# A recurrent stage: values centred while they are turned to tokens, and inverse roots by logarithm and exponential

### Which function is being tuned?

```python
LNX_EPS = 1e-5 * RWKV_HEAD
kk = heads(k * k_k)
kk = kk / jnp.maximum(jnp.sqrt(jnp.sum(kk * kk, axis=-1, keepdims=True)), 1e-12)
# S_t = S_{t-1} diag(decay_t) + (S_{t-1} a_t) b_t^T + v_t k_t^T ;  y_t = S_t r_t
y = rwkv7_recurrence(rh, dh, kh, vh, -kk, kk * ah)
mu = jnp.mean(y, axis=-1, keepdims=True)
var = jnp.mean(jnp.square(y - mu), axis=-1, keepdims=True)
y = ((y - mu) * lax.rsqrt(var + LNX_EPS)).reshape(B, S, D)
y = y * lnx_w + lnx_b
bonus = jnp.sum(rh * kh * r_k, axis=-1, keepdims=True) * vh
out = ((y + bonus.reshape(B, S, D)) * g) @ w_o
```

### Which lines change?

The values are multiplied by (identity minus 1/64 of `bones`) as they are turned to tokens, so that the output of the recurrence has mean zero in each head; the mean of the output and its subtraction are gone, and the output's square is taken by ScalarE straight from PSUM. Inverse roots are exp(-0.5 ln(x)): the logarithms of lengths and spreads stand together at level 1, the exponentials of the lengths stand before the decays at level 2, those of the spreads at level 4. The floor on the length becomes a ceiling on its inverse, and the four reciprocals are gone. The high and low parts of the output two turns back are written later in the turn. The bonus still takes the values as they were.

```diff
@@
             return 2 * j + s + 1
+        def logged(j, s):
+
+            return 4 * j + s + 1
+
+        def rooted(j, s):
+
+            return 4 * j + s + 3
+
         def rw_begin(eng):
             phase_done(eng, "rw_v")
@@
                         pool.wait_ge(sem(f"spilled{(M0['rw_v'] + s) % 2}"), 16 * 17)
                     pool.dma_start(RW_S[s]["v"], spill_ap[2, 2 * j + s]).then_inc(sem(f"rw_v{s}"), 16)
+            def centring():
+                pool.memset(tiny[:], 1e-30)
+                pool.tensor_scalar(kge[:], bones[:], -1.0 / 64, None, ALU.mult).then_inc(*once("rw_ctr0"))
+                pool.wait_ge(*after("rw_ctr0"))
+                pool.tensor_tensor(kge[:], kge[:], ident[:], ALU.add).then_inc(*once("rw_ctr"))
+
             def clear_u():
                 for s in range(2):
                     o = pool.memset(RW_C[s]["U"], 0.0)
@@
                     pool.wait_ge(sem("rw_kk0"), pv(j, s))
                     pool.tensor_tensor(t["in"][:, 1, :], t["in"][:, 1, :], t["t"], ALU.mult).then_inc(sem("rw_k1"), 1)
-            def floor(j):
+            def ceiling(j):
                 for s in range(2):
                     t = RW_T[s]
-                    pool.wait_ge(sem("rw_nrm"), pv(j, s))
-                    pool.tensor_scalar(t["sq"], t["sq"], 1e-12, None, ALU.max).then_inc(sem("rw_max"), 1)
+                    pool.wait_ge(sem("rw_nrm"), rooted(j, s))
+                    pool.tensor_scalar(t["sq"], t["sq"], 1e12, None, ALU.min).then_inc(sem("rw_max"), 1)
             def decayed(j):
                 for s in range(2):
@@
                     for b in range(2):
                         pool.wait_ge(sem(f"spilled{b}"), 16 * 16)
                     load(0)
+                    centring()
                     clear_u()
                     pool.wait_ge(sem("masks"), 1)
                     reset_t(0)
                 if t == 3:
                     keys(0)
                 if t == 5:
-                    floor(0)
+                    ceiling(0)
                 if t == 6:
                     decayed(0)
                 if t == 8:
@@
                     keys(j)
                 mask(i, "RB", ALU.is_ge)
                 if i < LAST:
-                    floor(j)
+                    ceiling(j)
                 mask(i, "RK", ALU.is_ge)
                 if i < LAST:
                     load_values(j)
@@
                     act.wait_ge(sem("rw_kk0"), pv(j, s))
                     act.activation(t["sq"], t["kk"], ACT.Square).then_inc(sem("rw_sq"), 1)
+            def length_logs(j):
+                for s in range(2):
+                    act.wait_ge(sem("rw_ss"), pv(j, s))
+                    act.activation(RW_T[s]["sq"], early(j, s)[0], ACT.Ln, bias=tiny[:, 0:1]).then_inc(sem("rw_nrm"), 1)
+
             def lengths(j):
                 for s in range(2):
-                    act.wait_ge(sem("rw_ss"), pv(j, s))
-                    act.activation(RW_T[s]["sq"], early(j, s)[0], ACT.Sqrt).then_inc(sem("rw_nrm"), 1)
+                    act.wait_ge(sem("rw_nrm"), logged(j, s))
+                    act.activation(RW_T[s]["sq"], RW_T[s]["sq"], ACT.Exp, scale=-0.5).then_inc(sem("rw_nrm"), 1)
             def decays(j, s):
                 t, s1 = RW_T[s], RW_S[s]["s1"][j % 2]
@@
                     if i > 1:
                         act.wait_ge(sem("rw_out"), pv(i - 2, s))
                     act.activation(RW_C[s]["y"][i % 2], ps[s][:, 0:S], ACT.Copy).then_inc(sem("rw_yc"), 1)
+                    if i:
+                        act.wait_ge(sem("rw_val"), pv(i - 1, s))
+                    act.activation(RW_C[s]["ysq"], ps[s][:, 0:S], ACT.Square).then_inc(sem("rw_ysq"), 1)
+
+            def spread_logs(i):
+                for s in range(2):
+                    act.wait_ge(sem("rw_var"), pv(i, s))
+                    act.activation(RW_C[s]["ysq"], q[3 * s][:, S:2 * S], ACT.Ln, scale=1.0 / 64, bias=eps_ln[:, 0:1])\
+                       .then_inc(sem("rw_sd"), 1)
             def spreads(i):
                 for s in range(2):
-                    act.wait_ge(sem("rw_var"), pv(i, s))
-                    act.activation(RW_C[s]["ysq"], q[3 * s][:, S:2 * S], ACT.Sqrt, scale=1.0 / 64, bias=eps_ln[:, 0:1])\
-                       .then_inc(sem("rw_sd"), 1)
+                    act.wait_ge(sem("rw_sd"), logged(i, s))
+                    act.activation(RW_C[s]["ysq"], RW_C[s]["ysq"], ACT.Exp, scale=-0.5).then_inc(sem("rw_sd"), 1)
             def high(i):
                 for s in range(2):
@@
                     gates(0)
                     squares(0)
                 if t == 5:
+                    length_logs(0)
                     lengths(0)
                     for s in range(2):
                         decays(0, s)
@@
                             rw_begin(act)
                         taken(i, "AK")
                         if i < LAST:
-                            lengths(j)
+                            length_logs(j)
                         if i:
-                            spreads(fin)
+                            spread_logs(fin)
                     elif lv == 2:
                         taken(i, "RB")
-                        if i > 1:
-                            high(i - 2)
                         if i < LAST:
+                            lengths(j)
                             decays(j, 0)
                     elif lv == 3:
                         taken(i, "RK")
@@
                             decays(j, 1)
                     elif lv == 4:
                         taken(i, "tok")
+                        if i:
+                            spreads(fin)
                         for s in range(2):
                             act.wait_ge(sem("rw_tt"), pv(i, s))
                             act.activation(RW_C[s]["T5"][0:64], corner(3 * s), ACT.Copy).then_inc(sem("rw_tc"), 1)
@@
                                 lower(j, s)
                         if i:
                             split_high(act, UP0 + fin + 4)
+                        if i > 1:
+                            high(i - 2)
             outputs(LAST)
             high(LAST - 1)
+            spread_logs(LAST)
             spreads(LAST)
             high(LAST)
             split_high(act, UP0 + LAST + 4)
@@
                 flat = lambda w: w[slot][:, :, :].rearrange("p k n -> p (k n)")
                 if j == 0:
                     pe.wait_ge(sem("w_lo"), UP0 + 1)
-                pe.wait_ge(sem("rw_sd"), pv(j, s))
+                pe.wait_ge(sem("rw_sd"), logged(j, s))
                 o = q[3 * s][:, 0:S]
                 for k in range(2):
                     c = slice(512 + 256 * k + P * s, 512 + 256 * k + P * s + P)
@@
                 for s in range(2):
                     pe.wait_ge(sem("rw_sq"), pv(j, s))
                     if j > 1:
-                        pe.wait_ge(sem("rw_yd"), pv(j - 2, s))
+                        pe.wait_ge(sem("rw_ysq"), pv(j - 2, s))
                     pe.matmul(early(j, s)[0], bones[:], RW_T[s]["sq"], start=True, stop=True).then_inc(sem("rw_ss"), 1)
             def bonus(j):
                 for s in range(2):
                     pe.wait_ge(sem("rw_rk"), pv(j, s))
-                    pe.wait_ge(sem("rw_nrm"), pv(j, s))
+                    pe.wait_ge(sem("rw_nrm"), logged(j, s))
                     pe.matmul(early(j, s)[1], bones[:], RW_T[s]["t"], start=True, stop=True).then_inc(sem("rw_bs"), 1)
-
-            def means(i):
-                for s in range(2):
-                    pe.wait_ge(sem("rw_yc"), pv(i, s))
-                    pe.matmul(ps[s][:, 0:S], bones[:], RW_C[s]["y"][i % 2], start=True, stop=True).then_inc(sem("rw_mu"), 1)
             def spreads(i):
                 for s in range(2):
@@
                     d = RW_S[s]
                     pe.wait_ge(sem("rw_taken"), part(i, s, "RK"))
                     pe.wait_ge(sem(f"rw_v{s}"), 16 * i + 16)
-                    for x, src in enumerate((d["bt"][:, 0:P], d["kt"][:, 0:P], d["v"][:, 0:P], d["v"][:, P:S])):
-                        mm = pe.transpose(q[3 * s + 2][:, P * x:P * x + P], src, ident[:])
+                    for x, src in enumerate((d["bt"][:, 0:P], d["kt"][:, 0:P])):
+                        pe.transpose(q[3 * s + 2][:, P * x:P * x + P], src, ident[:])
+                    if i == 0 and s == 0:
+                        pe.wait_ge(*after("rw_ctr"))
+                    for x in range(2):
+                        mm = pe.matmul(q[3 * s + 2][:, P * (2 + x):P * (3 + x)], d["v"][:, P * x:P * x + P], kge[:], start=True, stop=True)
                     mm.then_inc(sem("rw_part"), 1)
             def last_rows(i):
@@
                     if i < LAST:
                         pe.wait_ge(sem("rw_bon"), pv(i + 1, s))
                     else:
-                        pe.wait_ge(sem("rw_yd"), pv(i - 1, s))
+                        pe.wait_ge(sem("rw_ysq"), pv(i - 1, s))
                     for h in range(2):
                         o = ps[s][rng(h), 0:P]
```

(54 more changed lines are left out.)

### What did one profiled run look like?

The page is one execution under the profiler, slowest core; times in us unless marked ns, Lnnn a source line. Parts: engine busy times, 40 slices in busy tenths (PEclk is TensorE's granted clock), DMA queues, the critical chain, the costliest instruction groups (busy, mean ns, idle before and its releaser), DMA issues.

```text
span 3271.1 us, 65053 instructions
## 1 busy us (share of the span) xinstructions
PE 3153.8 (96%) x23138; PEld 2728.7 (83%) x23138; DVE 2283.9 (70%) x3397; ACT 1504.8 (46%) x2119; POOL 363.7 (11%) x539
## 2 busy tenths in 40 slices
PE   7999999889999999999999999999999999999998
PEld 6887878777887887888888888888888888888887
DVE  6657756588877888776766767776667767666675
ACT  5543434466645665443444434444444434444343
POOL 2001013020033442200000000200002000000002
PEclk9999989989999999999999999999999999999999
DMA  6554446456762111666666666677446666666664
GB/s 196 161 155 115 132 131 175 136 144 177 212 197 78 39 35 32 180 185 188 186 188 183 186 186 188 174 187 187 143 118 185 180 192 185 189 189 186 183 184 142
DMA packets 1001280, 524.23 MB, mean 160 GB/s; under 512 B 25750, under 2 KB 996396, under 8 KB 1000620
## 3 DMA queue, kind: packets, MB, share of 16 engines
q1 hardware_dynamic: 995756, 507.99, 55.1%
q0 software_dynamic: 4560, 13.05, 1.2%
q10 hardware_dynamic: 816, 1.11, 0.1%
HBM read 513.69 MB, written 8.39 MB: 160 GB/s over the span
## 4 chain that ended last, share of the span: by engine, by line
PE 82%; DVE 8%; issue 4%; ACT 4%; POOL 1%; DMA 0%; ACTq 0%; DVEq 0%; POOLq 0%; SPq 0%
PE proj L304 49%; PE proj L306 25%; DVE w_low L259 1%; ACT w_high L272 1%; DVE g L316 1%; PE side L2319 1%; PE side L840 1%; DVE w_low L275 1%; ACT w_high L253 0%; PE side L2300 0%; PE side L548 0%; DVE g L2766 0%; DVE g L2770 0%; PE side L2432 0%; ACT a_scratch L1703 0%
## 5 line engine op out<-in xcount | busy, mean ns | idle before, releaser
L304 PE MATMUL proj<-b_pair,w_high 128*128 128x512 f32 x3872 | 1384.8, 402 | 24.5 <-DVE b_pair L1110 9.5
L304 PE MATMUL proj<-a_pair,w_high 128*128 128x512 f32 x3664 | 1297.1, 399 | 37.1 <-DVE a_pair L1757 10.2
L275 DVE TENSOR_TENSOR w_low<-w_raw,w_high 128x1024 fp32r<-128x1024 f32 x688 | 837.2, 1225 | 404.2 <-ACT w_high L272 401.5
L306 PE MATMUL proj<-b_pair,w_low 128*128 128x256 f32 x3872 | 1089.4, 281 | 0.0
L306 PE MATMUL proj<-a_pair,w_low 128*128 128x256 f32 x3664 | 1028.5, 281 | 0.0
L272 ACT ACTIVATE w_high<-w_raw 128x1024 fp32r<-128x1024 f32 x696 | 732.3, 1057 | 529.8 <-PE proj L306 522.7
L304 PEld LDWEIGHTS proj<-b_pair,w_high 128*128 128x128 f32 x3872 | 735.9, 190 | 206.4 <-issue 13.0
L304 PEld LDWEIGHTS proj<-a_pair,w_high 128*128 128x128 f32 x3664 | 692.0, 189 | 206.3 <-issue 19.5
L306 PEld LDWEIGHTS proj<-b_pair,w_low 128*128 128x128 f32 x3872 | 738.8, 191 | 0.2
L306 PEld LDWEIGHTS proj<-a_pair,w_low 128*128 128x128 f32 x3664 | 695.9, 190 | 0.1
L259 DVE TENSOR_TENSOR w_low<-w_raw,w_high 128x1024 fp32r<-128x1024 f32 x276 | 350.3, 1277 | 246.4 <-ACT w_high L253 240.3
(11 more groups left out here) (579 smaller groups left out, 2650.0 us busy)
## 6 DMA issues: line engine op xcount, KB each, us to landing
w_raw<-in_mlp_w_up_dram SPq DMA_DIRECT2D x256, 512.0 KB, 4.2
w_raw<-in_mlp_w_down_dram SPq DMA_DIRECT2D x256, 512.0 KB, 3.9
w_raw<-in_w_in_dram SPq DMA_DIRECT2D x112, 512.0 KB, 3.8
w_raw<-in_rwkv_w_rkv_dram SPq DMA_DIRECT2D x96, 512.0 KB, 4.2
w_raw<-in_w_kvf_dram SPq DMA_DIRECT2D x64, 512.0 KB, 4.1
w_raw<-in_w_out_dram SPq DMA_DIRECT2D x32, 512.0 KB, 3.9
w_raw<-in_rwkv_w_o_dram SPq DMA_DIRECT2D x32, 512.0 KB, 3.9
w_raw<-in_fox_w_q_dram SPq DMA_DIRECT2D x32, 512.0 KB, 4.0
```

Source lines behind the costliest of these rows:

```text
L275: eng.tensor_tensor(wl[slot][:], raw[slot][:], wh[slot][:].bitcast(F32), ALU.subtract)\
L304: pe.matmul(ps[bank][:, :].rearrange("p (a n) -> p a n", a=2), wh[slot][:, k, :], pair[:, :, kk, :], start=kk == 0, stop=False)
L306: mm = pe.matmul(ps[bank][:, 0:S], wl[slot][:, k, :], pair[:, 0, kk, :], start=False, stop=kk == KT - 1)
```

### What were the times without the change?

| | before |
|---|---|
| median of 3 runs | 3277.1 us (3276.89 to 3284.33) |
| profiled execution, its time | 3273.67 us |
| profiled execution, span | 3271.1 us |
| mean granted clock of TensorE | 0.980 |
| PE busy over the span | 3153.8 us (96%) |
| DVE busy over the span | 2283.9 us (70%) |
| ACT busy over the span | 1504.8 us (46%) |
| POOL busy over the span | 363.7 us (11%) |
| DVE reciprocals of the spreads, two groups of eight | 13.9 us each |
| DVE reciprocals of the lengths, two groups of eight | 14.0 us each |
| PE products with the mean (L2285), eight of `g` | 5.6 us busy, 431 ns each instruction |

### Did it help?

The edit saved 0.62% of the run time.

| | before | after |
|---|---|---|
| median | 3278.3 us (4 runs, 3276.9 to 3284.3) | 3254.2 us (4 runs, 3248.7 to 3259.4) |
| ratio after to before | | 0.9938, 95% interval 0.9919 to 0.9956 |
| span of the profiled execution | 3271.1 us | 3253.5 us |
| VectorE busy | 2283.9 us | 2221.6 us |
| ScalarE busy | 1504.8 us | 1524.3 us |

Faster by 0.62%, about 20 us. From here on a turn's *pitch* is the time from the first product of the sum of squares in one turn to that of the next (L2274 before, L2307 after). The *stage* runs from the first causal product of turn 0 to the first residual addition behind the recurrence. Both are differences of starts in the timelines.

The account below looks back on a forecast made before the run. TensorE was taken to set the pace in the recurrence: 1.6 us a turn, 11 us in about seven turns, plus 2 to 3 us at the end, together 13 to 14 us, giving 3263 us, range 3256 to 3272 us.

Parts of the forecast that it names:

- TensorE sets the pace, busy 35.46 of 37.00 us: In the recurrence's turns TensorE was taken as the limit, so VectorE's savings count only where TensorE waits.
- two idle times of TensorE: Waits before the next system (0.82 us) and the state product (0.25 us), claimed to return at most 1.1 us a turn.
- The product that took the output's mean: Two halves on TensorE in each turn; removing them was claimed to free some 1.06 us a turn.
- the centring product: Replaces two transposes for each half; claimed to add 0.13 us for each of four products, 0.5 us a turn.
- The sum of a turn: Gain per recurrence turn: 1.06 + 1.0 - 0.5 = 1.6 us, in about seven turns 11 us.
- The slower clock: TensorE's clock in the turns could add or take a little; fewer gaps might spare turns lasting 2 us longer.
- The end of the stage: Where nothing overlaps, reciprocals, mean and centring go and about 3.3 us of work comes in: 2 to 3 us won.
- one more table load: At the end, a logarithm and exponential following each other were claimed to add one load of 1.28 us.
- the loads stayed three: Within a turn, table loads were claimed to stay three, the logarithm's in place of the root's.
- The danger that was named: ScalarE becomes the pace where the mean was and slower-clock stretches spread; the kernel ends at about 3280 us, not faster.

### Why was the prediction right in its direction and wrong in where the time comes from?

**Time.** 3263 us was forecast with a range of 3256 to 3272 us. The median is 3254.2 us, 2 us below the range; the ratio of 0.9938 on the 3277.1 us that the forecast started from gives 3256.8 us, just inside. Faster was right. The gain was put at 13 to 14 us and is about 20 us.

(A turn is measured here from its first product for the sum of squares of the keys to that of the next turn.)

**The main cause is VectorE's reciprocals, not TensorE's products.** The four reciprocals of 1.75 us each a turn stood in one stretch in which VectorE's timeline shows no wait, from 1134.17 to 1161.6 us in this turn of the kernel before. Near its end stand the keys (L2525), for which ScalarE waited 1.87 us before it could square them and go on to the sigmoids that the next turn's first products on TensorE need. VectorE's four reciprocals and, last, ScalarE's wait:

```profile
1134.17 1.75 DVE L2551 RECIPROCAL g<-g 128x256 f32<-128x256 f32 x1 [0.26 <-POOL g L2041]
...
1141.77 1.75 DVE L2551 RECIPROCAL a_scratch<-a_scratch 128x256 f32<-128x256 f32 x1
...
1148.29 1.74 DVE L2627 RECIPROCAL g<-g 128x256 f32<-128x256 f32 x1
...
1153.61 1.75 DVE L2627 RECIPROCAL a_scratch<-a_scratch 128x256 f32<-128x256 f32 x1
...
1158.98 0.42 ACT L2116 ACTIVATE g<-g 128x256 f32<-128x256 f32 x1 [1.87 <-DVE g L2525]
```

With only the logarithms and exponentials in their place, and the mean taken as before, the kernel took 3254.0 us (ratio 0.9932), the whole gain. With only the centring it took 3277.9 us (1.0006), none. Putting the lengths' pair back into the changed kernel cost 14 us (3268.6 us), and putting the spreads' pair back cost 13 us (3267.0 us), by the ratios 13 and 12 us; either pair alone lengthens a turn at full clock from 34.9 to about 36 us. The later place of the output's high and low parts came with all these kernels but the centring alone and was never run by itself; the two pairs' costs already make up the whole gain, so little is left for it.

**"TensorE sets the pace, busy 35.46 of 37.00 us"** was the step that failed. That share was no proof: 1.54 us of the 37.00 us were idle, and a busy time with modelled ends can hold waiting too. By the starts of the same products in the same order a turn without the reciprocals was 1.8 us shorter. The prediction took two idle times of TensorE, 0.82 us ahead of the next turn's system of equations and 0.25 us ahead of the product for the state, as the most that VectorE could give back, 1.07 us. It rightly blamed the second length's reciprocal for the larger one: with the lengths' reciprocals put back it returned, 0.80 us.

**The product that took the output's mean was booked at its full 1.06 us a turn, less 0.5 us for the centring product.** The centring product was sized well: from the start of the products that turn the values to tokens to the level's products behind them, it is 1.48 us instead of 1.03 us, 0.45 us more. The mean product was not. Put back into the changed kernel it cost 0.62 us a turn and left the total at 3255.6 us, not to be told from 3254.2 us; 0.44 us of it went into time that the products around it take anyway. With the reciprocals still there its removal gave nothing at all, since waits of 0.53 and 0.48 us took its place. Between the kernel with logarithms alone and the changed one the pitch differs by 0.1 us (35.0 against 34.9 us), not by the 0.56 us of the sum.

**The sum of a turn came out right by luck.** It was 1.6 us, and the turns at full clock went from 36.6 to 34.9 us, 1.7 us. But 1.8 us came with the reciprocals, which were put at 1.1 us, and 0.1 us with the centring, which was put at 0.56 us. The two errors cancel.

**The slower clock** was allowed as a little to either side; that fewer idle times might spare such turns was named. In the profiled runs two of the second to sixth turns had it before, 39.01 and 39.36 us against 36.6 us, and none after: 5.2 us of the difference between these two profiles. The first turn has such a stretch in both. In windows of 2 us of the kernel before the granted clock goes from full speed, 2.4 GHz, to half, 1.2 GHz, at the end of the 0.82 us in which TensorE waits ahead of the next system, and back some 7 us later:

```profile
1066.00:1068.00 2.00, 2.00 (x30) 1.87 (x28) 1.97 (x2) 1.13 (x4) 0.00 (x0) 1.00 0.03 4
1068.00:1070.00 2.00, 1.18 (x12) 1.00 (x10) 1.95 (x7) 0.28 (x1) 1.78 (x3) 0.92 0.00 0
1070.00:1072.00 2.00, 2.00 (x26) 1.78 (x30) 1.97 (x2) 0.00 (x0) 2.00 (x3) 0.50 0.00 0
...
1076.00:1078.00 2.00, 2.00 (x66) 1.91 (x66) 1.21 (x6) 1.25 (x2) 0.00 (x0) 0.87 0.03 8
```

Every kernel of this study with the lengths' reciprocals (four) had such turns among the second to sixth, each time behind that wait, and those without (four) had none, though with the spreads' reciprocals put back TensorE waits 0.52 and 0.48 us at the start of a turn. With three products on TensorE in the wait, which left 0.34 us of it, they stayed (turns of 37.7 and 37.9 us, 3271.1 us in all). What sets them off is open, and each kernel has one profile.

**The end of the stage** was to give 2 to 3 us. From the first product for the sum of squares in the last turn but one to the first residual addition behind the recurrence it is 76.9 us after and 77.8 us before, 0.9 us. The lower clock hides the rest: from 1268 to 1274 us TensorE ran at half clock in the last turn of the kernel after, and at full clock in the last turn before. The same products, from the last level to the last ones of the joint part, took 11.8 us instead of 9.1 us from start to start, 2.8 us that the change had to make good; the stretch ahead of them is 1.6 us shorter. Behind them, where nothing of a next turn overlaps, it is 14.8 us instead of 16.9 us to the residual addition, 2.1 us less and within the 2 to 3 us of the forecast, although a term of that sum was too small. It booked one more table load, and the trace has two: behind the last turn the kernel after loads a table for the logarithm and one for the exponential, the kernel before none. Within a turn the loads stayed three, as the prediction has it. The Trainium skill, "ScalarE: Activation LUTs", section "Table sets: the hidden batching unit", names one set that holds both the exponential and the logarithm, for a single load. This trace differs: the logarithm and the exponential behind it loaded one each, 1.28 us, in every turn.

**Not forecast:** the projection ahead of the recurrence, in which the first turn's lengths are prepared. From its last sigmoid to the recurrence's first products it took 107.5 to 108.3 us in the four kernels with the lengths' reciprocals and 104.8 to 105.9 us in the four without: two reciprocals (3.5 us) on VectorE cost about 2.5 us there.

**The danger that was named,** ScalarE becoming the pace with its new squares and exponentials, didn't come: ScalarE is busy 25.1 us in a turn of 34.8 us. With the centring alone TensorE does wait 0.48 us for ScalarE's sigmoids, but the output's squares were done by then, and ScalarE had itself waited 0.86 us for VectorE's keys: there too VectorE is what is late.

### What carries over to other kernels?

Where several engines are each busy for most of a stage, the share of busy time of TensorE doesn't say that TensorE is the limit. Follow the engine that runs without a pause through the stretch that everybody waits behind, and compare starts, not only idle times. Time taken off that engine pays in part: of the 3.5 us that two reciprocals take, about 1.0 us shows in the length of a turn, and VectorE has pauses in the changed kernel (25.6 us busy in a turn of 34.9 us) that can take up the rest. A reciprocal of 1.75 us that ScalarE can replace by a logarithm and an exponential, with as many table loads a turn as the root had, is worth removing. A product of 1.06 us on TensorE at a place where the levels wait on each other cost 0.62 us.

### What did the runs show of the hardware?

- A reciprocal of 128x256 f32 on VectorE takes 1.75 us, a product of the same size 0.42 us, about a quarter. The Trainium skill, "VectorE: DVE Perf Modes", section "First, the fixed hardware budget", says that the reciprocal is worked out by an iterative divide with a repeat count of 8; whether its length comes from this no run here shows.
- The same 3.5 us of VectorE time, put back at either of two places of a turn, cost the same 1.0 to 1.1 us a turn, by different waits: 0.80 us ahead of the next system in one case, 0.52 and 0.48 us at the turn's start in the other.
- Idle times in TensorE's timeline undercount: two waits of 1.07 us together were shown in a turn, its busy time left 1.54 us, and the starts of the same products give 1.8 us.
- TensorE's granted clock fell from 1.00 to 0.50 at the end of a wait of 0.82 us and came back some 7 us later; a turn with such a stretch was 2.4 to 2.8 us longer.
